# Bank pairs of the sample attention: two for the scores, one for products and sums

**Profile.** One profiled execution on the slowest core, in us unless ns is written; L12 is line 12 of the kernel. 1 busy time (PEld: TensorE's weight loads), 2 busy tenths in 40 slices (PEclk: granted clock), 3 DMA queues, 4 the chain that ended last, 5 costly groups with the idle time before them and its releaser, 6 DMA issues.

```text
span 1651.4 us, 32611 instructions; the slowest of 8 cores (1646.1 to 1651.4 us)
## 1 busy us (share of the span) xinstructions
PE 1486.5 (90%) x12145; PEld 742.2 (45%) x12268; DVE 702.3 (43%) x1257; ACT 780.2 (47%) x1281; POOL 323.0 (20%) x389
## 2 busy tenths in 40 slices
PE   1889886898989999999999999999998999999995
PEld 0434441333334545645555455456444444444443
DVE  0247554433444766420341665431132447622217
ACT  0646446545451557224254384823334356852256
POOL 1047631000000444100101143410010116200001
PEclk9999997999999999999999999999999999999997
DMA  9967740226626337944134243324324434544402
GB/s 177 276 145 131 118 77 1 51 52 111 120 52 156 68 61 125 161 75 78 31 64 90 52 78 56 73 52 85 71 52 79 82 72 78 131 99 77 77 1 102
DMA packets 23735, 146.03 MB, mean 88 GB/s; under 512 B 2464, under 2 KB 5024, under 8 KB 8096
## 3 DMA queue, kind: packets, MB, share of 16 engines
q0 software_dynamic: 16848, 120.99, 40.7%
q1 hardware_dynamic: 6736, 22.97, 4.0%
HBM read 250.25 MB, written 10.49 MB: 158 GB/s over the span
## 4 chain that ended last, share of the span: by engine, by line
PE 75%; ACT 10%; issue 7%; DVE 4%; DMA 3%; POOL 0%; ACTq 0%; DVEq 0%; POOLq 0%
PE ps L672 31%; PE ps L682 21%; PE ps L706 7%; PE ps L728 4%; DMA RING<-W 3%; ACT ARENA L774 2%; PE ps L628 2%; PE ps L696 2%; PE ps L609 2%; PE ps L653 2%; PE ps L599 2%; ACT ps L798 1%; ACT HP L842 1%; PE ps L655 1%; PE ps L694 1%
## 5 line engine op out<-in xcount | busy, mean ns | idle before, releaser
L672 PE MATMUL ps<-ARENA,RING 128*128 128x512 bf16 (+2 forms) x2329 | 469.9, 354 | 10.2 <-issue 5.2
L672 PEld LDWEIGHTS ps<-ARENA,RING 128*128 128x128 bf16 x2368 | 228.0, 98 | 232.6 <-issue 27.1
L1079 POOL DMA_DIRECT2D RING<-W x111 | 61.8, 557 | 990.4 <-PE ps L672 388.9
L682 PE MATMUL ps<-HS,RING 128*128 128x352 bf16 (+1 forms) x1268 | 237.1, 341 | 10.1 <-ACT ARENA L800 3.5
L682 PE MATMUL ps<-HP,RING 128*128 128x512 bf16 x986 | 232.7, 384 | 8.6 <-issue 2.9
L1004 DVE SCALAR_TENSOR_TENSOR ARENA<-ps,COEF,ARENA 128x352 f32<-128x352 f32 (+2 forms) x208 | 129.0, 631 | 239.0 <-PE ps L672 238.9
L798 ACT ACTIVATE ps<-ps,VEC 128x512 f32<-128x512 f32 (+1 forms) x224 | 134.5, 601 | 187.1 <-PE ps L682 185.0
L1004 DVE SCALAR_TENSOR_TENSOR RP<-ps,COEF,RP 128x512 f32<-128x512 f32 x160 | 119.2, 749 | 164.3 <-PE ps L672 162.6
L682 PEld LDWEIGHTS ps<-HS,RING 128*128 128x128 bf16 x1280 | 122.6, 98 | 115.1 <-issue 17.3
L774 ACT ACTIVATE ARENA<-ps 128x1024 bf16<-128x1024 f32 (+1 forms) x132 | 119.4, 905 | 84.0 <-PE ps L628 83.5
L682 PEld LDWEIGHTS ps<-HP,RING 128*128 128x128 bf16 x1024 | 96.3, 98 | 125.8 <-issue 20.9
(11 more groups left out here) (108 smaller groups left out, 1609.5 us busy)
## 6 DMA issues: line engine op xcount, KB each, us to landing
RING<-W POOLq DMA_DIRECT2D x111, 1024.0 KB, 9.3
ARENA<-xT SPq DMA_DIRECT2D x3, 1408.0 KB, 16.4
ARENA<-xS SPq DMA_DIRECT2D x1, 4224.0 KB, 22.0
yP<-RP SPq DMA_DIRECT2D x8, 512.0 KB, 5.5
RP<-xP SPq DMA_DIRECT2D x1, 2048.0 KB, 17.0
RP<-xP POOLq DMA_DIRECT2D x1, 2048.0 KB, 47.1
ARENA<-xH SPq DMA_DIRECT2D x1, 2048.0 KB, 24.6
yS<-ARENA SPq DMA_DIRECT2D x4, 512.0 KB, 2.7
```

Of the source, the lines that this page charges most:

```text
L672: i = pe.matmul(ps[:, b, 0:tw], slot[:, kc, m % 4 * 128:(m % 4 + 1) * 128], src[:, kc, c0:c0 + tw], start=kc == 0, stop=kc == 7)
L682: i = pe.matmul(ps[:, b, 0:tw], slot[:, kc, m % 4 * 128:(m % 4 + 1) * 128], H[s][:, kc, a0:a0 + tw], start=kc == 0, stop=kc == 7)
```

**Starting point.**

| | us |
|---|---|
| median of 3 runs | 1679.72 |
| lowest and highest run | 1659.22, 1715.85 |
| profiled execution, its own time | 1653.2 |
| its span in the profile, slowest core | 1651.4 |
| TensorE busy in that span | 1486.5 (90%) |
| ScalarE, VectorE busy | 780.2 (47%), 702.3 (43%) |
| chain that ended last, TensorE's share | 75% |

**Reference program.**

```python
s_loc = jnp.einsum('bnqhgd,bnshd->bnhgqs', qb, kb) * ATTN_SCALE
s_loc = jnp.where(mask[None, :, None, None], s_loc, NEG_INF)
s_ctx = jnp.einsum('bnqhgd,bchd->bnhgqc', qb, k_ctx) * ATTN_SCALE
logits = jnp.concatenate([s_loc, s_ctx, sink_column], axis=-1)
p = jax.nn.softmax(logits, axis=-1)
o = einsum('bnhgqs,bnshd->bnqhgd', p[..., :band], vb) + einsum('bnhgqc,bchd->bnqhgd', p[..., band:], v_ctx)
...
mlp = jnp.square(jax.nn.relu(h @ w1 + b1)) @ w2 + b2
```

**Modification.** In section C2 the banks 6 and 7 go from products and sums to the scores: the scores take the pairs (0, 1) and (6, 7) in turn, products and sums always take (2, 3). Before, the scores always took (0, 1), products and sums (2, 3) and (6, 7) in turn. The sections B and C keep their banks.

```diff
-                "B": {"lin": [4, 5], "po": [(2, 3), (6, 7)], "st": []},
-                "C": {"lin": [4, 5], "po": [(2, 3)], "st": [(6, 7)]},
-                "C2": {"lin": [4, 5], "po": [(2, 3), (6, 7)], "st": []},
+                "B": {"lin": [4, 5], "po": [(2, 3), (6, 7)], "st": [], "sc": [(0, 1)]},
+                "C": {"lin": [4, 5], "po": [(2, 3)], "st": [(6, 7)], "sc": [(0, 1)]},
+                "C2": {"lin": [4, 5], "po": [(2, 3)], "st": [], "sc": [(0, 1), (6, 7)]},
...
+                pair = bank("sc")
                 for b in range(2):
-                    banks.fill(q, b, step + (b,), (exp_set, step))
+                    banks.fill(q, pair[b], step + (b,), (exp_set, step))
...
-                    mm = pe.matmul(ps[:, half, 0:4 * nqw], k_ap, ...)
+                    mm = pe.matmul(ps[:, pair[half], 0:4 * nqw], k_ap, ...)
...
-                    pair = bank("po")
-                    banks.fill(q, pair[0], ("po", s, u), (ao_set, (s, u)))
-                    banks.fill(q, pair[1], ("pd", s, u), (den_set, (s, u)))
-                pv_bank, den_bank = pair
+                    pv_bank, den_bank = bank("po")
+                    banks.fill(q, pv_bank, ("po", s, u), (ao_set, (s, u)))
+                    banks.fill(q, den_bank, ("pd", s, u), (den_set, (s, u)))
...
-                act.activation(PT[...], ps[:, 0:2, 0:4 * nqw], AF.Exp, scale=SCALE).then_inc(*exp_set.on(step))
+                act.activation(PT[...], ps[:, b:b + 2, 0:4 * nqw], AF.Exp, scale=SCALE).then_inc(*exp_set.on(step))
```

More of the change, by code:

```diff
@@ L521, in pe_program @@
         q = After(pe)
-        n = {"lin": 0, "st": 0, "po": 0}
+        n = {"lin": 0, "st": 0, "po": 0, "sc": 0}
         pool = {"A": {"lin": list(range(8)), "po": [], "st": []},
[3 rows of a table removed]
[3 rows of a table added]
                 "T": {"lin": [4, 5], "po": [], "st": [(6, 7)]},
@@ L627, in pe_program @@
                     k_ap = KC[rows, jp, e * 128:(e + 1) * 128] if blk == "ctx" else KT[s][rows, jp, e * 128:(e + 1) * 128]
-                    mm = pe.matmul(ps[:, half, 0:4 * nqw], k_ap, Q[s][rows, 4 * jp:4 * jp + 4, qcol:qcol + nqw], start=True, stop=True)
+                    mm = pe.matmul(ps[:, pair[half], 0:4 * nqw], k_ap, Q[s][rows, 4 * jp:4 * jp + 4, qcol:qcol + nqw], start=True, stop=True)
                 mm.then_inc(*sc_mm.on(step))
@@ L767, in act_program @@
                 nqw = UNITS[s][KEYS[s][k][0]][4]
-                no = SC_NO[(s, k)]
+                no, b = SC_NO[(s, k)], banks.of(step + (0,))
                 q.wait_ge(sc_mm, step)
@@ L773, in act_program @@
                     q.wait_ge(pv_mm, ("pv",) + SC_ORDER[no - PT_SLOTS])
-                act.activation(PT[:, no % PT_SLOTS, 0:8 * nqw].rearrange("p (j n) -> p j n", j=2), ps[:, 0:2, 0:4 * nqw], AF.Exp, scale=SCALE).then_inc(*exp_set.on(step))
+                act.activation(PT[:, no % PT_SLOTS, 0:8 * nqw].rearrange("p (j n) -> p j n", j=2), ps[:, b:b + 2, 0:4 * nqw], AF.Exp, scale=SCALE).then_inc(*exp_set.on(step))
             elif kind == "rec":
```

**Estimate beforehand.** TensorE was taken as busy most of the time, losing mainly at score waits; a third of 17.4 us, about 6 us, survives. Given 1653.2 us profiled and a 1679.72 us median, it predicted 1666 us (1645 to 1692), without an explicit sum.

**Outcome.** About level: a run takes 0.3% less time than it did.

| | before | after |
|---|---|---|
| median of 9 runs each, us | 1659.73 | 1654.84 |
| lowest run, us | 1655.81 | 1648.19 |
| ratio to the kernel before, 95% interval | | 0.997 [0.9955, 0.9984] |
| first score to last product of the sample and prompt attention, mean of 8 cores, us | 411.3 | 404.7 |

The kernel became faster by 0.3%, about 5 us, clear of the measurement's scatter but far within 2%. The median of 1679.72 us known before came from three executions; over nine the kernel before has 1659.73 us. (Ratios, and the means over cores further down, leave out the executions in which the four cores of one die ran at a lower clock and took longer.) The table's last row is worked out from the starts of the first score matmul (L628, in the kernel after L629) and of the last product matmul (L653) on each core, averaged over the cores: 6.6 us less.

What follows compares the result with a forecast made beforehand.

Steps and rivals of the forecast that it cites:

- A second pair takes the score waits away: Sample attention, 300 to 510 us: a second pair of score banks removes TensorE's waits for the exponential, 17.4 us in 20 waits.
- the upper bound: Score waits from 300 to 510 us: the gain can be at most 17.4 us, about 1% of the program.
- Not all of it will come through, the first product will wait for the last multiply: Single product pair, unit shown: of 2.08 us of score waits, some 1.8 us return as L653 waiting for L977.
- About a third survives: Stretch where the change acts: a third of the 17.4 us of score waits, about 6 us, remains as gain.
- The chain of sum, logarithm, exponential and queued squares doesn't get shorter: Steps ahead of a unit's last multiply (L977): the change doesn't shorten them; 402.31 to 407.38 us from L970 to L977's end.
- The way to the other side: First products (L653) wait about 3 us in each of 13 units: 39 us in, 17 out, near 1700 us; no separate chance.
- The base: Whole program before the change: measured median 1679.72 us, profiled execution 1653.2 us, with executions scattering by more than the effect.

**Why the prediction was right.**

The prediction was no change that would count, 1666 us, with about 6 us surviving of a gain of at most 17.4. Measured were 1654.84 us against 1659.73, 4.9 us less, ratio 0.997 [0.9955, 0.9984].

**The main cause of the outcome**: in the stretch where it acts, the change swaps one wait of TensorE for another. Scores no longer wait for the exponential before them (33.5 us to 14.7 us over the sample attention of one core, 18.8 us less), and a unit's first product now waits for the unit before to be multiplied out of the one bank left for products (none to 11.9 us, 10 waits). With 0.6 us more for the MLP's banks, 6.3 us remain, and the attention stretch of the same core became 5.9 us shorter.

**"A second pair takes the score waits away"** was right, to the row: from 300 to 510 us they went from 17.4 us to nothing. The 14.7 us left lie ahead of the section that the change touches. The 17.4 us called the upper bound were a little short: the section starts at 292 us, and from there the waits were 18.8 us.

**"Not all of it will come through, the first product will wait for the last multiply"** was right, and for the unit it was read from nearly exact: some 1.8 us were forecast from the 2.08 us of score waits and a margin of 0.27 us, 1.76 us came, and from that unit's last product to the next unit's first it is 7.74 us where it was 7.65. That it came so near is in part chance: a wait of 0.65 us of an MLP step for its bank came in too, which the forecast did not have and which delayed TensorE before it reached the product. The cause was shown, not only read: with products freed early and the second score pair kept (the division left out), the wait for the multiply was zero in every unit and the kernel took 1637.22 us, ratio 0.9864. Against the kernel with the same early multiply and the old banks (0.9968) the exchange of banks is then worth 17 us, not 5; in the attention alone it is some 20 us, of which 16 us are idle time of TensorE and 4.5 us go with a granted clock of 1.00 in place of 0.98 (core 4).

**"About a third survives"** was of the right size, by judgement more than by count: 10 of 20 units wait, 1.2 us each on average, and 6.3 of 18.8 us survive. The prediction's reckoning, that the product waits come because the score waits go, was right as well. With the single product pair alone, without the second score pair, the product waits were 2.4 us and the time of the slowest core was unchanged (ratio 1.0001 [0.9986, 1.0016]); the attention stretch was 3.0 us longer. Behind the score waits the lost pair was nearly free. Most of the 11.9 us is the same idle time, met at the next gate.

**"The chain of sum, logarithm, exponential and queued squares doesn't get shorter"** was right: in the unit that the prediction read, it took 7.38 us from the start of the last product to the end of the multiply, before and after. After the change, about half of the 4.4 us from the read of the sums (397.91 us) to the start of the multiply (402.30) is the queue: the reciprocal was ready at 400.04 us, and the multiply still had to wait for a square of the MLP (L985) that stood ahead of it on VectorE and itself waited 2.55 us for ScalarE. This is read from the timeline; no run took the queue away and left the reciprocal.

**The way to the other side**, 3 us of wait in each of 13 units and 1700 us, did not come: the longest wait was 1.9 us on the core read, 2.1 us on any core. In the unit read, TensorE had scores and MLP steps to do for 3.7 of the 5.1 us from the read of the sums (L970, 397.91 us) to the end of the multiply (402.98).

**The base**: 1666 us was counted from a median of 1679.72 us that lay some 20 us above what nine executions gave (1659.73), and 6 us off that gives 1674; the other 8 us were taken off by judgement. The change itself was sized well, 6 us forecast and 4.9 measured.

Still open: why the early multiply alone is 0.3% faster in the time of the slowest core while its attention stretch is no shorter and its span, averaged over the cores, only 1.1 us.

**What to carry to other kernels.**

When a buffer is taken from one use to give to another, look up how much margin the giver has at the moments when the taker waits today: a margin that exists only because of the wait that is removed will not be there afterwards. Here, in the unit read, 0.27 us of margin beside 2.08 us of waits gave the size of the return wait. And to learn whether a gain was lost or only met the next gate, take away the next gate as well, with a control that has the old banks: 5 us became 17. A change of 0.3% in the slowest core is seen better in the span averaged over all cores and executions.

**What the runs showed of the hardware.**

Worth knowing is how much the cores of one execution differ behind a stretch that is the same on all: the convolution took between 506.4 and 519.2 us from its first to its last matmul over the cores of all five kernels measured. In the stretch from 760 to 1285 us, core 1 after had a granted clock of 0.98, full speed being 2.4 GHz, where core 4 had 0.99. A difference of 5 us in the span of the slowest core is below that, so for a change of this size the repeated times decide whether, and the stretch itself decides why.

The granted clock and the waits went together: from 300 to 500 us it was 1.00 on all eight cores of the kernel with the fewest waits there (two score pairs, early multiply) and 0.98 to 1.00 on those of the other four. On the core read, 4.5 of the 20.6 us between two of these kernels were shorter busy time at 1.00 against 0.98. That the waits are what lowers the clock is not shown.
